# The normed input's tiles at another spacing, with wider shift columns and a smaller descriptor memory

## The chip, the cores and the metric

One core of one Trainium2 chip. The metric is the device time in microseconds of one launch; the median of 3 runs before the change is 2902.47 us (2901.33 to 2911.04).

## The reference, cut to what matters

Two transformer blocks run after one another on a sequence of 256 tokens with 1024 features, in fp32. Each block has two layers, and each layer has the same frame: a modulated norm and an FFN, a modulated norm and a token mixer, a modulated norm and a second FFN.

```python
def modulate(x, gain, shift, scale):
    return rms_norm(x, gain) * (1.0 + scale[:, None]) + shift[:, None]

def swiglu(h, w1, w3, w2):          # D_FF = 2816
    return (jax.nn.silu(h @ w1) * (h @ w3)) @ w2

h = modulate(x, norm_ffn1[l], sh1, sc1)
...
```

The mixers of the first block are a gated delta rule beside latent attention (`w_in` projects `h` to all of their inputs, and gates weigh their two outputs). In the second block the first layer mixes by a state-space scan, which also runs over a context sequence, and the second by window means. The second block runs the first FFN on the context as well, so there are nine FFNs. The output is the last norm of `x`.

## The kernel before

**Layout.** Activations are kept transposed: 128 partitions hold 128 features of a tile, and a row of 256 fp32 values (1024 bytes) holds the tokens. `x` has `KD` = 8 such tiles, an FFN's hidden state `u` has `FT` = 22. `h`, the normed and modulated input of a stage, has 8.

**Three passes.** Every large product keeps fp32 accuracy by splitting both operands into a rounded high part and a low part (fp32r): `three_pass` (lines 605 to 609) issues three matmuls into the same accumulator, high weights on the high input, low weights on the high input, high weights on the low input. The weights are the stationary operand (128 columns), the input's tile is the moving operand (256 columns). So `h` exists as `h_hi` and `h_lo`, and likewise `u`, `oa`, `ob`, `y`, `gy`.

**Weight stream.** All weights come in 852 units of eight 128x128 tiles (512 KB) in the order of use. SyncE loads a unit into one of 8 slots of `raw` (`load_units`, line 583), ScalarE rounds it into `w_hi` (`split_hi`, line 558), VectorE subtracts to get `w_lo` in the place of `raw` (`split_lo`, line 570), and TensorE multiplies a unit once `lo_ready` says so. The slot is free again when `unit_done` counts the unit. Beside this, the matrices that yield shift, scale and gate come as 328 rows of 512 KB, loaded by ScalarE's queue and reduced on VectorE (`ada_dot`, line 647).

**An FFN** (`ffn_tensor`, line 1005). In its first half 44 units, 22 for each of two matrices, are multiplied with the 8 tiles of `h`: 24 matmuls a unit. ScalarE and VectorE turn each pair of results into a tile of `u`. In its second half 22 units are multiplied with the 22 tiles of `u`, 66 matmuls for each of the 8 output tiles. The other stages use `h` in the same way: `project_tensor` (line 1278), `gates` (line 2367, where units on `oa`, `ob` and `h` take turns), `ssd_in` (line 2564) and `mix` (line 2802).

**Folded norms.** Seven of the nine FFNs begin before their norm's factor is known. `fold_high` and `fold_low` (lines 824 to 847) scale `x` into the `h` tiles without the factor, and the first four units multiply these. So that the shift can be added after the factor, each tile of `h_hi` and `h_lo` has `PAD` = 2 more columns behind its 256, which hold the shift (lines 706 to 711), and those four units stream 258 columns (`TW`; `folded_start`, lines 963 to 980). VectorE multiplies their products, 258 columns wide, by `length`, the factors with ones behind them (line 1189); the column behind the products is then the shift's share (lines 1111, 1197). The true `h` tiles are written over the others as soon as these are used (lines 1104, 1204). All other matmuls take columns 0 to 255 of each tile.

**What sets the order.** Each engine has its own program, written out stage by stage, and waits on counting semaphores; nothing is reordered at run time. TensorE runs the matmuls of a stage unit by unit.

**Where the change lies.** Lines 30, 31 (`PAD`, `TW`), 381, 382 (the two arrays of `h`), 385 and 460 (`length`, `fold_out`, which are `TW` wide) and 3472. `h_hi[:, k]` is `fold_hi[:, k, 0:T]`, so the distance between two tiles is the width of a row of `fold_hi`: 258 fp32 values, 1032 bytes. Allocation runs in the order of the code from address 0 of each partition, where the descriptor memory of the dynamic DMA takes 16 KB by default, and rounds each tensor up to 32 bytes. `over` (line 508) lays the tensors of the stages over one another behind the last fixed one.

Of the kernel before, what the change touches and what calls it, by code (L numbers as in the profile page):

```python
# [10 lines left out]
F32, F32R, I32 = mybir.dt.float32, mybir.dt.float32r, mybir.dt.int32  # L11
AX = mybir.AxisListType

P = 128
T = 256
D = 1024
KD = D // P
# [9 lines left out]
ADA_UNITS = 60  # L27
SQ_STEPS = 2 * (KD - 1) - 1
HEAD_SPLITS = (9, 11, 13)
PAD = 2  # L30
TW = T + PAD
SUM_AFTER, ROW_AFTER = 2, 4

HEADS = 8
# [334 lines left out]
class Program:  # L369
    def __init__(self, nc, ctx, stages, dram):  # L370
# [3 lines left out]
        sb = lambda name, shape, dt=F32: ctx.enter_context(nc.sbuf_tensor(name, shape, dt))  # L374
# [3 lines left out]
        self.ada_w = sb("ada_w", [P, ADA_SLOTS, D])  # L378
        self.ada_raw = sb("ada_raw", [P, self.n_ada])
        self.x = sb("x", [P, KD, T])  # L380
        self.fold_hi = sb("h_hi", [P, KD, TW], F32R)
        self.fold_lo = sb("h_lo", [P, KD, TW], F32R)
        self.h_hi = self.fold_hi[:, :, 0:T]
        self.h_lo = self.fold_lo[:, :, 0:T]
        self.length = sb("length", [P, TW])
        self.tmp = sb("tmp", [P, KD, T])
# [72 lines left out]
        self.y_lo = self.over("y_lo", 40960, [P, KD, T], F32R)  # L459
        self.fold_out = self.over("fold_out", 69760, [P, 4, TW])  # L460
        self.gate_t = self.over("gate_t", 64512, [P, 2, T])
# [228 lines left out]
def prep_vector(p, dve, st):  # L690
# [15 lines left out]
    if st.folds:  # L706
        shift = mod[:, 0].unsqueeze(2).broadcast_to([P, KD, PAD])
        v.tensor_scalar(p.fold_hi[:, :, T:TW], shift, 1.0, None, ALU.mult).then_inc(p.sem["mod_prep"], 1)
        dve.wait_ge(p.sem["mod_prep"], prep + st.n_vec + 1)
        v.tensor_tensor(p.fold_lo[:, :, T:TW], shift, p.fold_hi[:, :, T:TW].bitcast(F32), ALU.subtract).then_inc(  # L710
            p.sem["mod_prep"], 1)
# [2770 lines left out]
```

## Time and profile before

| What | Value |
|---|---|
| Median of 3 runs | 2902.47 us |
| Least and most | 2901.33 and 2911.04 us |
| Profiled execution: span from its first to its last instruction (the profile gives no other time of it) | 2906.7 us |
| TensorE busy | 2789.1 us, 96% |
| VectorE busy | 2289.3 us, 79% |
| ScalarE busy | 1500.2 us, 52% |
| GpSimd busy | 443.7 us, 15% |
| DMA, mean over the span | 218 GB/s |

PE is TensorE's matmuls and PEld its weight loads, DVE is VectorE, ACT ScalarE, POOL GpSimd, SP SyncE. A matmul's time runs from its start to its modelled end; matmuls are pipelined, so that two or three are in flight at once and a mean duration is longer than the distance from one start to the next. L607 is line 607 of the kernel. A row of the timeline begins with the start and the duration in us.

### The profile page before, as it was taken

The numbers are of one execution on the slowest core, as the hardware profiler recorded it, in microseconds if no ns is written. First come the engines' busy times: TensorE is split into PE (matmuls) and PEld (weight loads), VectorE is DVE, ScalarE is ACT, GpSimd is POOL, SyncE is SP. The second block draws the span as 40 slices with busy tenths as digits, with TensorE's granted clock in tenths as the row PEclk, the third lists the DMA queues.
The fourth block names the chain that finished last, engine by engine and source line by source line (L and its number), as shares of the span: only waits on it lengthen the run. The fifth ranks groups of instructions, "written<-read, shape, count | busy, mean of one in ns | idle before, by whom it ended". The sixth has DMA issues, their size and how long they took to land.

```text
span 2906.7 us, 62065 instructions
## 1 busy us (share of the span) xinstructions
PE 2789.1 (96%) x24636; PEld 2707.0 (93%) x24636; DVE 2289.3 (79%) x3726; ACT 1500.2 (52%) x2555; POOL 443.7 (15%) x487
## 2 busy tenths in 40 slices
PE   5999989999999998999999999999999999999998
PEld 5999978999999998789999998899987999999998
DVE  7999766679978786666898898798877889777654
ACT  3435655564454475554545446544776644544642
POOL 0015012010110210200004011201036101102102
PEclk9999999999999999999999999999999999999999
DMA  8996403458968752135797894488421589676453
GB/s 337 348 361 208 150 17 117 142 184 329 357 233 286 237 174 81 66 110 188 263 337 255 304 335 163 146 327 338 161 94 66 181 302 343 225 274 211 137 183 129
DMA packets 173162, 632.28 MB, mean 218 GB/s; under 512 B 19216, under 2 KB 19600, under 8 KB 172560
## 3 DMA queue, kind: packets, MB, share of 16 engines
q1 hardware_dynamic: 124128, 450.82, 43.8%
q10 hardware_dynamic: 48816, 178.41, 17.4%
q8 instruction: 154, 2.52, 0.3%
q14 instruction: 64, 0.52, 0.1%
HBM read 628.10 MB, written 1.05 MB: 216 GB/s over the span
## 4 chain that ended last, share of the span: by engine, by line
PE 82%; DVE 10%; ACT 4%; issue 1%; DMA 1%; POOL 0%; ACTq 0%; DVEq 0%; SPq 0%; POOLq 0%
PE psum L607 24%; PE psum L609 24%; PE psum L608 24%; DVE w_lo L577 3%; DVE qkv L1448 1%; ACT w_hi L565 1%; DVE xl L2730 1%; PE psum L2828 1%; PE psum L2848 1%; PE psum L1829 1%; PE psum L2842 1%; DVE ada_w L650 1%; PE psum L623 1%; DMA raw<-stream_dram 1%; ACT sm L2325 1%
## 5 line engine op out<-in xcount | busy, mean ns | idle before, releaser
L607 PE MATMUL psum<-h_hi,w_hi 128*128 128x256 f32 (+1 forms) x4464 | 1265.1, 283 | 3.8 <-DVE w_lo L577 1.6
L608 PE MATMUL psum<-h_hi,w_lo 128*128 128x256 f32 (+1 forms) x4464 | 1258.5, 282 | 0.0
L609 PE MATMUL psum<-h_lo,w_hi 128*128 128x256 f32 (+1 forms) x4464 | 1256.6, 281 | 0.0
L577 DVE TENSOR_TENSOR w_lo<-raw,w_hi 128x1024 fp32r<-128x1024 f32 x852 | 1072.2, 1262 | 152.3 <-ACT w_hi L565 151.0
L565 ACT ACTIVATE w_hi<-raw 128x1024 fp32r<-128x1024 f32 x852 | 876.1, 1055 | 363.7 <-DMA raw<-stream_dram 181.7
L607 PEld LDWEIGHTS psum<-h_hi,w_hi 128*128 128x128 f32 x4464 | 847.1, 190 | 12.8 <-DVE h_lo L1204 5.2
L609 PEld LDWEIGHTS psum<-h_lo,w_hi 128*128 128x128 f32 x4464 | 845.6, 189 | 0.0
L608 PEld LDWEIGHTS psum<-h_hi,w_lo 128*128 128x128 f32 x4464 | 844.4, 189 | 0.8 <-issue 0.7
L607 PE MATMUL psum<-u_hi,w_hi 128*128 128x256 f32 x1584 | 442.6, 279 | 1.0 <-ACT length L1161 1.0
L609 PE MATMUL psum<-u_lo,w_hi 128*128 128x256 f32 x1584 | 442.4, 279 | 0.0
L608 PE MATMUL psum<-u_hi,w_lo 128*128 128x256 f32 x1584 | 442.4, 279 | 0.0
L650 DVE CUSTOM_DVE_ANT_0 ada_w<-ada_w,tmp 128x1024 f32<-128x1024 f32 x312 | 388.0, 1259 | 1.4 <-ACT tmp L657 1.3
L1141 ACT ACTIVATE gate<-psum 128x256 f32<-128x256 f32 x180 | 69.1, 384 | 528.7 <-PE psum L609 527.0
L608 PEld LDWEIGHTS psum<-u_hi,w_lo 128*128 128x128 f32 x1584 | 301.1, 190 | 0.0
L607 PEld LDWEIGHTS psum<-u_hi,w_hi 128*128 128x128 f32 x1584 | 297.4, 188 | 1.2 <-ACT length L1161 1.2
L609 PEld LDWEIGHTS psum<-u_lo,w_hi 128*128 128x128 f32 x1584 | 297.9, 188 | 0.0
L757 POOL TENSOR_TENSOR tmp<-x 128x256 f32<-128x256 f32 x63 | 71.9, 1145 | 1149.3 <-DVE x L1264 1132.2
L1242 DVE TENSOR_TENSOR mid<-gate,psum 128x256 f32<-128x256 f32 x180 | 75.9, 422 | 164.7 <-ACT gate L1141 162.8
L1183 DVE TENSOR_TENSOR u_lo<-mid,u_hi 128x256 fp32r<-128x256 f32 x194 | 87.1, 449 | 6.2
L1448 DVE SCALAR_TENSOR_TENSOR qkv<-conv_in,par,qkv 128x256 f32<-128x256 f32 x144 | 81.3, 566 | 9.2 <-ACT conv_in L1368 5.8
L761 POOL TENSOR_TENSOR tmp<-tmp 128x256 f32<-128x256 f32 x60 | 82.5, 1376 | 4.7
L751 POOL TENSOR_TENSOR tmp<-tmp 128x256 f32<-128x256 f32 x24 | 20.4, 852 | 359.2 <-ACT tmp L836 357.5
(456 smaller groups left out, 3554.9 us busy)
## 6 DMA issues: line engine op xcount, KB each, us to landing
raw<-stream_dram SPq DMA_DIRECT2D x852, 512.0 KB, 4.2
ada_w<-ada_dram ACTq DMA_DIRECT2D x328, 512.0 KB, 5.3
tmp<-c_dram ACTq DMA_DIRECT2D x8, 512.0 KB, 4.1
x<-x_dram SPq DMA_DIRECT2D x1, 1024.0 KB, 10.1
ctx_x<-ctx_dram ACTq DMA_DIRECT2D x1, 1024.0 KB, 4.8
means<-means_dram ACTq DMA_DIRECT2D x1, 1024.0 KB, 5.2
out_dram<-tmp SPq DMA_DIRECT2D x4, 256.0 KB, 2.4
const<-const_dram SPq DMA_DIRECT2D x1, 785.0 KB, 13.4
```

Of the source, the lines that this page charges most:

```text
L565: p.nc.scalar.activation(p.w_hi[:, slot].rearrange("p k m -> p (k m)"), p.raw[:, slot], ACT.Copy).then_inc(p.sem["hi_ready"], 1)
L577: p.nc.vector.tensor_tensor(p.w_lo[:, slot].rearrange("p k m -> p (k m)"), p.raw[:, slot], p.w_hi[:, slot].rearrange("p k m -> p (k m)").b ...
L607: mm(out, p.w_hi[:, slot, k], hi, start=start, stop=False, skip_group_check=skip)
L608: mm(out, p.w_lo[:, slot, k], hi, start=False, stop=False, skip_group_check=skip)
L609: return mm(out, p.w_hi[:, slot, k], lo, start=False, stop=stop, skip_group_check=skip)
L650: p.nc.vector.tensor_tensor_reduce(p.ada_w[:, slot], p.ada_w[:, slot], row, 1.0, 0.0, ALU.mult, ALU.add, p.ada_raw[:, s : s + 1]).then_inc ...
L757: p.nc.gpsimd.tensor_tensor(to, x[:, m], x[:, m], mult).then_inc(p.sem["sq_ready"], 1)
L761: p.nc.gpsimd.tensor_tensor(p.sq_sum, p.sq_sum, to, ALU.add).then_inc(p.sem["sq_ready"], 1)
L1141: nc.scalar.activation(gate_of(p, st, t), p.psum[:, up_bank(st, t), 0:T], ACT.Silu).then_inc(p.sem["gate_act"], 1)
L1183: nc.vector.tensor_tensor(p.u_lo[:, low_tile(st, t)], mid_of(p, st, t), p.u_hi[:, t].bitcast(F32), ALU.subtract).then_inc(p.sem["mid_ready ...
L1242: nc.vector.tensor_tensor(mid_of(p, st, t), gate_of(p, st, t), p.psum[:, up_bank(st, t), T : 2 * T], ALU.mult).then_inc(p.sem["mid_step"], 1)
L1448: nc.vector.scalar_tensor_tensor(out, src[:, j : j + T], w[:, t, j : j + 1], out, ALU.mult, ALU.add).then_inc(p.sem["conv_step" if j < 2 e ...
```

## The change

The constant `PAD` becomes 4, so that 260 columns are streamed where 258 were. The rows of the two arrays become 384 values wide, 1536 bytes, whatever `TW` is. The two arrays take 12,288 bytes of a partition each in place of 8,256. The descriptor memory becomes 4 KB.

```diff
-PAD = 2
+PAD = 4
 TW = T + PAD
+ROW = 384
...
-        self.fold_hi = sb("h_hi", [P, KD, TW], F32R)
-        self.fold_lo = sb("h_lo", [P, KD, TW], F32R)
+        self.fold_hi = sb("h_hi", [P, KD, ROW], F32R)
+        self.fold_lo = sb("h_lo", [P, KD, ROW], F32R)
...
-    nc = bacc.Bacc("TRN2", target_bir_lowering=False, num_devices=1)
+    nc = bacc.Bacc("TRN2", target_bir_lowering=False, num_devices=1, dynamic_dma_scratch_size=4096)
```

No instruction is added, removed or moved. The operands of those that use the shift columns are wider, and addresses differ.

## Rows read from the trace of the kernel before

**Rows 1.** The page: span, busy time of TensorE, chain by engine and by line.

```profile
span 2906.7 us, 62065 instructions
...
PE 2789.1 (96%) x24636; PEld 2707.0 (93%) x24636; DVE 2289.3 (79%) x3726; ACT 1500.2 (52%) x2555; POOL 443.7 (15%) x487
...
PE 82%; DVE 10%; ACT 4%; issue 1%; DMA 1%; POOL 0%; ACTq 0%; DVEq 0%; SPq 0%; POOLq 0%
PE psum L607 24%; PE psum L609 24%; PE psum L608 24%; DVE w_lo L577 3%; DVE qkv L1448 1%; ACT w_hi L565 1%; DVE xl L2730 1%; PE psum L2828 1%; PE psum L2848 1%; PE psum L1829 1%; PE psum L2842 1%; DVE ada_w L650 1%; PE psum L623 1%; DMA raw<-stream_dram 1%; ACT sm L2325 1%
```

**Rows 2.** Groups by line and shape, line 607; lines 608, 609 have its counts. Columns: busy us, mean ns.

```profile
L607 PE MATMUL psum<-h_hi,w_hi 128*128 128x256 f32 x4240 | 1199.4, 283 | 3.3 <-DVE w_lo L577 1.6 <-DVE h_lo L1204 1.1 <-DVE h_lo L2722 0.2
...
L607 PE MATMUL psum<-u_hi,w_hi 128*128 128x256 f32 x1584 | 442.6, 279 | 1.0 <-ACT length L1161 1.0
...
L607 PE MATMUL psum<-h_hi,w_hi 128*128 128x258 f32 x224 | 65.7, 293 | 0.5 <-DVE h_lo L844 0.5
...
L607 PE MATMUL psum<-oa_hi,w_hi 128*128 128x256 f32 x128 | 37.1, 290 | 0.0
L607 PE MATMUL psum<-gy_hi,w_hi 128*128 128x256 f32 x128 | 37.0, 289 | 1.2 <-DVE gy_lo L3042 1.2
...
L607 PE MATMUL psum<-ob_hi,w_hi 128*128 128x256 f32 x128 | 35.7, 279 | 0.0
...
L607 PE MATMUL psum<-y_hi,w_hi 128*128 128x256 f32 x128 | 35.6, 278 | 0.0
```

**Rows 3.** Timeline of TensorE: two rows each of three stretches, 336 matmuls apart.

```profile
700.21 0.28 PE L607 MATMUL psum<-h_hi,w_hi 128*128 128x256 f32 x1
...
739.97 0.28 PE L607 MATMUL psum<-h_hi,w_hi 128*128 128x256 f32 x1
...
760.03 0.28 PE L607 MATMUL psum<-u_hi,w_hi 128*128 128x256 f32 x1
...
798.11 0.28 PE L607 MATMUL psum<-u_hi,w_hi 128*128 128x256 f32 x1
...
1520.02 0.28 PE L607 MATMUL psum<-u_hi,w_hi 128*128 128x256 f32 x1
...
1559.60 0.28 PE L607 MATMUL psum<-u_hi,w_hi 128*128 128x256 f32 x1
```

**Rows 4.** Windows, one FFN's first half. Busy (instructions) of PE, PEld, DVE, ACT, POOL; PEclk, DMA share, GB/s.

```profile
60.00:160.00 100.00, 100.00 (x848) 100.00 (x847) 94.26 (x150) 41.11 (x52) 0.00 (x0) 1.00 0.92 345
```

**Rows 5.** Windows: second halves of two FFNs, then `y` of the second layer, then `gy`.

```profile
175.00:225.00 50.00, 50.00 (x427) 50.00 (x426) 49.21 (x62) 19.97 (x19) 17.09 (x11) 1.00 0.99 369
755.00:805.00 50.00, 50.00 (x443) 50.00 (x443) 49.15 (x65) 24.18 (x28) 13.48 (x13) 1.00 0.95 356
1345.00:1373.00 28.00, 28.00 (x241) 28.00 (x240) 19.62 (x32) 15.05 (x20) 1.39 (x2) 1.00 0.57 187
2260.00:2296.00 36.00, 36.00 (x315) 35.54 (x314) 29.79 (x51) 22.11 (x33) 0.00 (x0) 1.00 0.55 184
```

**Rows 6.** Timeline of TensorE: first matmul of four units in a row, 24 matmuls each.

```profile
581.73 0.28 PE L607 MATMUL psum<-h_hi,w_hi 128*128 128x256 f32 x1
...
584.57 0.28 PE L607 MATMUL psum<-oa_hi,w_hi 128*128 128x256 f32 x1
...
587.31 0.28 PE L607 MATMUL psum<-ob_hi,w_hi 128*128 128x256 f32 x1
...
590.03 0.28 PE L607 MATMUL psum<-oa_hi,w_hi 128*128 128x256 f32 x1
```

**Rows 7.** Writes of the shift columns; products of 258 columns. Columns: ns least/median/most.

```profile
L708 DVE TENSOR_SCALAR h_hi<-mod x7: 166/168/171, 597.7 to 2685.1; 128x16 fp32r<-128x16 f32 x7
...
L1189 DVE TENSOR_TENSOR fold_out<-psum,length x28: 406/410/416, 628.0 to 2722.8; 128x258 f32<-128x258 f32 x28
```

**Rows 8.** The page: DMA queues, packets, MB, share of 16 engines.

```profile
q1 hardware_dynamic: 124128, 450.82, 43.8%
q10 hardware_dynamic: 48816, 178.41, 17.4%
q8 instruction: 154, 2.52, 0.3%
q14 instruction: 64, 0.52, 0.1%
```

## The prediction

> **What bounds the kernel now.** I read the page first, for the engine that is full and for the chain that ended last [rows 1]. TensorE is busy 2789.1 of 2906.7 us, and lines 607, 608 and 609, the three matmuls of `three_pass`, are 24% of the span each on the chain: 72%, some 2,093 us. A saving per matmul is therefore a saving of time, and the question is what the time from one matmul to the next depends on. The groups by line and shape [rows 2] give the counts: on each of the three lines 4,240 matmuls stream a tile of the normed input (`h`, 256 columns), 224 stream it with the shift columns (258), 1,584 stream the hidden tiles of an FFN (`u`), and four times 128 stream `oa`, `ob`, `y` and `gy`. The means there, 283 and 279 ns, are no spacing: matmuls overlap. So I took starts from the timeline, two rows that lie 336 matmuls apart, for three undisturbed stretches [rows 3]: `h` takes 39.76 us, 118.3 ns a matmul; `u` in one FFN 38.08 us, 113.3 ns; `u` in another FFN 39.58 us, 117.8 ns. I call these the `h` beat, the fast beat and the slow beat.
>
> Which stretch has which beat is seen in the windows. In the first half of all nine FFNs, where only `h` streams, 100 us hold 848 matmuls [rows 4], shown there for the first FFN; the others have 847 or 848 per 100 us, or as many in proportion. That is 118.3 ns each once the two or three that were in flight at the window's start are taken off. None of the nine differs. In the second halves, where only `u` streams, 50 us hold either 427 (slow) or 443 (fast) [rows 5]: three FFNs fast, five slow, and one that starts fast and becomes slow after the short matmuls of another norm stand between. The other long stretches on tiles 1024 bytes apart are `y` (one layer slow, 241 in 28 us, the other fast) and `gy` (fast, 315 in 36 us) [rows 5]. The granted clock is 1.00, the 2.4 GHz level, in every row of rows 4 and 5, so neither the clock nor its throttle tells the beats apart. The beat also does not come from the stage: in one stage an `h` unit of 24 matmuls takes 2.84 us, the `oa` unit straight after it 2.74 and the `ob` unit after that 2.72 [rows 6]. With the same weights, banks and waits, what differs is the moving tile. `u`, `oa`, `ob`, `y` and `gy` lie 1024 bytes apart, `h` 1032, so seven of eight `h` tiles start on another offset against a 64-byte grid than the first one. That is my reading: tiles that all have one offset fall into the fast or the slow beat and stay in it until something breaks the stream; tiles with eight offsets never settle and pay 118.3.
>
> **The change, part by part.** *Spacing 1536.* All eight tiles get one offset. At the fast beat an `h` matmul saves 5.0 ns, at the slow one 0.5. There are 3 x 4,240 = 12,720 of them: 63.6 us if all are fast, 6.8 if all are slow. How many will be fast I can only take from the tiles that have one offset now: of the 12 long stretches of rows 5 five are fast, one half so. Rows 6 show that a beat passes from tensor to tensor while nothing breaks the stream, so an FFN's second half should now inherit the beat of its first. I take half fast: 12,720 x (0.5 x 5.0 + 0.5 x 0.53) = 35.2 us. `u` goes from a third fast to a half: a sixth of 4,752 x 4.46 ns = 3.5 us.
>
> What of this reaches the end: the three lines issue 3 x 6,560 = 19,680 matmuls [rows 2], at 117.8 ns 2,318 us, and 2,093 us of that are on the chain [rows 1], nine tenths. The rest is behind VectorE and ScalarE. So 0.9 x 38.7 = 34.8 us.
>
> What is late next: in the first FFN VectorE is busy 49.21 of 50 us and the DMA engines have a share of 0.99 at 369 GB/s, with `u` at the slow beat [rows 5]. There a faster beat may be lost to loads; but another FFN ran fast at 356 GB/s with VectorE at 49.15 of 50 [rows 5], so I take nothing off for the others, and less than 5 us (1,056 x 5.0 ns) for this one.
>
> *Four shift columns for two.* The 672 matmuls of 258 columns get two more. At 118.3 / 256 = 0.46 ns a column that is 0.6 us, on the path. The two VectorE writes of the columns handle 32 elements for 16: 168 ns now [rows 7], at most doubled, 14 x 0.17 = 2.4 us; nothing waits for them, and I take 0.2. The four products of 258 columns per folded FFN take 410 ns [rows 7]; two columns in 258 are 3 ns, 28 times 0.1 us.
>
> *Descriptor memory.* The queues that move data are of the hardware kind and hold nearly all bytes [rows 8]; the kernel issues its loads from SyncE and ScalarE and none from GpSimd. I cost it at nothing. No row shows the memory at work, so the bounds are no gain and, if the first FFN's loads at share 0.99 became 2% slower, some 3 us over its 170 us. It also moves every tensor by a whole number of 64 bytes, which by the allocations leaves `u`'s offset as it is.
>
> The sum: 34.8 less 0.8 is 34 us. Against the profiled execution 2906.7 - 34 = 2872.7; its span is 4.2 us (0.15%) above the median of the runs, and the page gives no more of its time than the span. Against the median: 2902.5 - 34 = 2868.
>
> The Trainium skill speaks against the change (SBUF — State Buffer, Specifications (TRN2)): memory is read in 16-byte lines, at full bandwidth as long as each line is hit at least twice. Streaming fp32 hits a line twice even where a tile starts eight bytes into one, so by that rule 1032 and 1536 would stream alike and the sum would be +0.8 us; it is rival A below. The trace agrees only in part: all nine `h` halves miss both beats of the other tiles.
>
> **The rivals.** *A. Spacing does not set the beat* (something else in the `h` stages does, such as reading one tile for every output). For it: the slow beat is only 0.5 ns from the `h` beat. Against: rows 6, one stage and three beats. Time 2902.5 + 0.8 = 2903. Chance 0.08.
>
> *B. One offset, but always the slow beat*, because the start of every FFN with its staggered waits breaks it. For it: seven of 12 stretches are slow or become so. Against: five are not. 0.9 x 6.8 = 6 us gained, 2897. If `u` inherits the slow beat as well, a third of 4,752 x 4.46 = 7 us is lost again: 2903. Chance 0.09.
>
> *C. Slower: the one offset is a bad one.* By the allocations, in steps of 32 bytes, `h` starts 32 bytes past a multiple of 64 and `u` on one. If that offset has a third beat, as far above the slow one as that is above the fast one (4.46 ns), 122.3 ns, then 12,720 x 4.0 x 0.9 = 46 us are lost: 2948. Every `h` matmul pays, from the first FFN on. It decides from 0.8 ns above the present beat (12,720 x 0.9 x 0.8 = 9 us). Against it: the first of the eight tiles has that very offset today, and one tile in eight at 122 would have to be made up by the others. Chance 0.06.
>
> **How the numbers follow.** The forecast, a mixture of beats, has 0.77. If all `h` and all `u` are fast it is 0.9 x (63.6 + 14.1) = 70 us, 2832; if only a fifth is fast, 0.9 x (6.8 + 11.4 - 2.8) = 14 us, 2889. About 0.3% (8.7 us) is what a measurement of this kernel can tell from no change, and the forecast lies beyond it: faster 0.77, same 0.17 (A and B), slower 0.06 (C). The range reaches from all fast, 2832, to just short of no change, 2900; outside lie A, half of B and C, 0.19 together. How many stretches are fast may change from run to run; the spread of the three runs, 10 us, is that of some four halves of an FFN (528 x 4.46 ns = 2.4 us each).
>
> **What would show it.** Right: in the first halves of FFNs 100 us hold either some 850 or some 885 matmuls, no longer 848 throughout; second halves have the beat of the first half before them; lines 607 to 609 lose time, VectorE and the loads keep theirs, with a higher share. Wrong: 848 everywhere (A), 851 everywhere (B), fewer than 848 (C), or fast beats with new idle time in front of line 607 for `w_lo`, where the loads took the gain.

## The result, and the profile after

The changed kernel takes 2888.35 us, the median of 4 runs (2880.11 to 2891.84); the kernel before, run beside it, 2903.45 (2901.33 to 2911.04). The ratio is 0.9942 [0.9922, 0.9963]: faster by 0.6%, 15.1 us, where 34 were forecast. Measured once more on another occasion (below, the run of the changed kernel again) the ratio was 0.9970 [0.9955, 0.9985], medians of 10 and 21 runs. Both say faster; how much differs by 7 us, and why is part of the finding.

The profiled execution spans 2885.2 us, 21.5 less than before's. The page's rows that answer to [rows 1, 8] (line numbers are one higher than before):

```profile
span 2885.2 us, 62065 instructions
...
PE 2765.3 (96%) x24636; PEld 2682.3 (93%) x24636; DVE 2289.4 (79%) x3726; ACT 1499.6 (52%) x2555; POOL 447.3 (16%) x487
...
q1 hardware_dynamic: 124128, 450.82, 44.0%
...
PE 81%; DVE 11%; ACT 5%; issue 1%; DMA 1%; POOL 0%; ACTq 0%; DVEq 0%; SPq 0%; POOLq 0%
```

TensorE lost 23.8 us of busy time at the same count of instructions. VectorE and ScalarE kept theirs within 0.6 us, the queues their packets and bytes. So the gain lies in the time from one matmul to the next and nowhere else. The windows show it, those that answer to [rows 4, 5] first (columns as there: window, its length, then busy and count of PE, PEld, DVE, ACT, POOL, then granted clock, DMA share, GB/s):

```profile
60.00:160.00 100.00, 100.00 (x860) 100.00 (x859) 94.97 (x154) 42.80 (x54) 0.00 (x0) 1.00 0.94 350
175.00:225.00 50.00, 50.00 (x443) 50.00 (x443) 49.71 (x63) 20.14 (x20) 17.10 (x11) 1.00 0.98 373
745.00:795.00 50.00, 50.00 (x427) 50.00 (x426) 49.15 (x68) 21.88 (x25) 12.15 (x11) 1.00 0.97 362
2245.00:2281.00 36.00, 36.00 (x306) 35.54 (x305) 29.25 (x45) 22.49 (x33) 2.22 (x3) 1.00 0.54 182
...
637.00:727.00 90.00, 90.00 (x766) 90.00 (x765) 79.28 (x127) 38.92 (x49) 0.00 (x0) 1.00 0.88 320
826.00:916.00 90.00, 90.00 (x774) 90.00 (x773) 70.92 (x112) 39.13 (x49) 0.00 (x0) 1.00 0.79 280
2306.00:2396.00 90.00, 90.00 (x773) 90.00 (x773) 77.52 (x123) 39.02 (x49) 0.00 (x0) 1.00 0.86 314
2413.00:2453.00 40.00, 40.00 (x342) 40.00 (x341) 39.45 (x56) 17.54 (x20) 10.12 (x9) 1.00 0.97 359
2819.00:2859.00 40.00, 40.00 (x355) 40.00 (x354) 23.48 (x23) 16.67 (x17) 13.06 (x9) 1.00 0.56 185
```

Such a count is read as a beat by taking off the 2.4 or so matmuls in flight at the window's left edge: 90 us / (774 - 2.4) = 116.6 ns. The first FFN's first half now holds 860 matmuls in 100 us where 848 stood [rows 4]: 116.6 ns. Of the nine first halves six hold 773 or 774 in 90 us (FFNs 1, 3, 5, 7, 8, 9), and three hold 766 or 767 (2, 4, 6): 117.8 ns, the slow beat known from before. None reaches the 885 per 100 us, 113.3 ns, that the forecast expected of half of them. The second halves are at the fast or the slow beat as they were [rows 5], four of nine fast where before three were and one in part. In this profile seven of the nine are fast behind a half at 116.7 or slow behind one at 117.8, but a second half does not simply take the beat of the half before it: FFN 7 goes from 773 in 90 us (116.7) to 342 in 40 us (117.8), FFN 9 to 355 (113.3). The last of the four rows is `gy`, which was not moved either: fast before, 306 in 36 us now, since it turns from the fast to the slow beat on the way.

Starts in the timeline say the same without the edge: two rows 336 matmuls apart as in [rows 3], then the units of the stage of [rows 6].

```profile
577.20 0.28 PE L608 MATMUL psum<-h_hi,w_hi 128*128 128x256 f32 x1
...
580.01 0.28 PE L608 MATMUL psum<-oa_hi,w_hi 128*128 128x256 f32 x1
...
582.73 0.28 PE L608 MATMUL psum<-ob_hi,w_hi 128*128 128x256 f32 x1
...
829.89 0.28 PE L608 MATMUL psum<-h_hi,w_hi 128*128 128x256 f32 x1
...
869.09 0.28 PE L608 MATMUL psum<-h_hi,w_hi 128*128 128x256 f32 x1
```

39.20 us for 336 is 116.7 ns a matmul, a beat that no tile of the kernel before had. And with the fast beat on both sides of it an `h` unit still takes 2.81 us to the 2.72 of `oa`: `h` has a beat of its own, lower than it was (2.84), but not the one of the other tiles.

The groups by line and shape answer to [rows 2], the shift columns' writes and products to [rows 7]:

```profile
L608 PE MATMUL psum<-h_hi,w_hi 128*128 128x256 f32 x4240 | 1193.9, 282 | 4.1 <-DVE w_lo L578 1.7 <-DVE h_lo L1205 1.2 <-DVE h_lo L2723 0.5
...
L608 PE MATMUL psum<-h_hi,w_hi 128*128 128x260 f32 x224 | 65.7, 293 | 0.5 <-DVE h_lo L845 0.5
...
L709 DVE TENSOR_SCALAR h_hi<-mod x7: 173/175/175, 593.2 to 2666.4; 128x32 fp32r<-128x32 f32 x7
...
L1190 DVE TENSOR_TENSOR fold_out<-psum,length x28: 410/414/428, 622.6 to 2704.7; 128x260 f32<-128x260 f32 x28
```

The two more shift columns cost next to nothing: the write 175 ns for 168, the product 414 for 410, and the matmuls with shift columns have the mean they had, 293 ns. There is no new idle time ahead of the matmuls: 4.1 us in front of line 608 for `h`, 1.7 of it for `w_lo`; it was 3.3 and 1.6.

**Where the 15 to 21 us come from.** Over all undisturbed stretches the mean `h` beat went from 118.36 to 117.03 ns, the `u` beat from 116.26 to 115.88. With the prediction's nine tenths for the share on the chain: 1.33 x 12,720 x 0.9 = 15.2 us and 0.38 x 4,752 x 0.9 = 1.6 us, 16.8 together, between the difference of the medians (15.1) and that of the spans (21.5). Nearly all of it is `h`. What `u` gave is luck of this execution: in experiment 11, the same kernel, `u` averages 117.27, slower than before.

### The profile page after: what moved, and what is told of

It reads as the page before. It is cut to its first block, busy times and chain, and to the rows that moved or that the text cites. A ratio compares the mean times of both kernels' runs of the same rounds, so it can differ in the third digit from the quotient of the medians.

```text
span 2885.2 us, 62065 instructions
## 1 busy us (share of the span) xinstructions
PE 2765.3 (96%) x24636; PEld 2682.3 (93%) x24636; DVE 2289.4 (79%) x3726; ACT 1499.6 (52%) x2555; POOL 447.3 (16%) x487
## 3 DMA queue, kind: packets, MB, share of 16 engines
q10 hardware_dynamic: 48816, 178.41, 17.4%
## 4 chain that ended last, share of the span: by engine, by line
PE 81%; DVE 11%; ACT 5%; issue 1%; DMA 1%; POOL 0%; ACTq 0%; DVEq 0%; SPq 0%; POOLq 0%
PE psum L608 23%; PE psum L610 23%; PE psum L609 23%; DVE w_lo L578 4%; DVE qkv L1449 1%; DVE ada_w L651 1%; ACT w_hi L566 1%; DVE xl L2731 1%; PE psum L2829 1%; PE psum L1830 1%; DMA raw<-stream_dram 1%; PE psum L2849 1%; PE psum L2843 1%; PE psum L624 1%; ACT sm L2326 1%
## 5 line engine op out<-in xcount | busy, mean ns | idle before, releaser
L762 POOL TENSOR_TENSOR tmp<-tmp 128x256 f32<-128x256 f32 x60 | 82.8, 1381 | 4.7
L2930 POOL TENSOR_TENSOR tmp<-bc,g_exp 128x256 f32<-128x256 f32 x64 | 55.4, 886 | 131.1 <-ACT g_exp L2891 96.0
```

The source lines that it names most:

```text
L762: p.nc.gpsimd.tensor_tensor(p.sq_sum, p.sq_sum, to, ALU.add).then_inc(p.sem["sq_ready"], 1)
```

## The experiments

What is disputed is what sets the beat. In the quoted expectations OFFSET is the theory that the place of the streamed tile on some grid sets it, SPACING that the distance between tiles does, STAGE that something else in the `h` stages does, ABSOLUTE that the place is counted from address 0 and not from the weights, PAD and MEMORY that the shift columns or the descriptor memory do, LEAD and CHANCE that what ran just before, or nothing that repeats, picks one of two beats at one place. The edits move tensors by a few bytes with an unused tensor in front of them; unless said otherwise they are made to the changed kernel and leave every instruction as it is. **Place** means, from here on, a streamed tile's start, modulo 128 bytes, counted from the start of the weights' tiles. In the changed kernel `h` has place 32 and `u`, which shares its place with `y`, `gy`, `oa` and `ob`, place 64. In the kernel before, the eight tiles of `h_hi` had eight places, 32, 40 and so on to 88. Those of `h_lo`, whose array begins 8,256 bytes (64 past a multiple of 128) further on, had the eight others, 96 to 120 and 0 to 24, so that the prediction's eight offsets are those of the high part alone.

**1. `h` at place 64, and `u` with it moved to 0.**

```diff
+        self.gap0 = sb("gap0", [P, 8])
         self.fold_hi = sb("h_hi", [P, KD, ROW], F32R)
...
+        self.gap1 = sb("gap1", [P, 8])
         self.length = sb("length", [P, TW])
```

> The changed kernel with 32 unused bytes ahead of the two arrays of h and 32 behind them: h starts on a multiple of 64 bytes, as u does; the distance of its tiles stays 1536. Theory OFFSET (where a tile starts against a 64-byte grid sets its fast beat: 113.3 ns on the grid, 116.7 ns 32 bytes past it; the slow beat is 117.8 on both): the long stretches on h are at 113.3 or 117.8 and none at 116.7; with two thirds of them fast 0.9 x 12,720 x 0.66 x 3.3 ns = 25 us less than the changed kernel, some 2863 us. Theory SPACING (1536 bytes, no multiple of 1024, costs the 3.3 ns): 116.7 or 117.8 as in the changed kernel, some 2888 us. Theory STAGE (the stages that read h cannot go faster than 116.7 whatever the address): the same, 2888 us.

Measured: 2905.18 us (2893.26 to 2911.06), ratio 0.9997 [0.9979, 1.0015]. The whole gain is gone. Windows of a first half, its second half, and the one first half that ran otherwise:

```profile
639.00:729.00 90.00, 90.00 (x766) 90.00 (x766) 79.30 (x126) 39.25 (x49) 0.00 (x0) 1.00 0.88 322
747.00:787.00 40.00, 40.00 (x339) 40.00 (x339) 39.52 (x58) 17.29 (x19) 7.96 (x8) 1.00 0.92 348
1589.00:1677.00 88.00, 88.00 (x779) 88.00 (x779) 82.39 (x128) 39.27 (x49) 10.94 (x11) 1.00 0.87 323
```

`h` now has exactly the two beats that `u` had at place 64: 766 in 90 us is 117.8 ns, 779 in 88 is 113.3. So STAGE falls: `h` can run at the fast beat in its own stage. SPACING falls with it, since the tiles still lie 1536 bytes apart. And `u`, moved to place 0, has neither beat; 339 in 40 us is 118.7 ns, in every second half, in `y` and in `gy`. The time was missed: 25 us less than the changed kernel was expected, from `h` fast in two thirds of its stretches, and it was in one of nine; and nothing was set down for `u` at a place worse than both, though the prediction's rival C had allowed for such a place.

**2. `u` at place 96, `h` left at 32.** Only `gap1` of the first experiment.

> The changed kernel with 32 unused bytes behind the two arrays of h: u, oa, ob, y and gy now start 32 bytes past a multiple of 64, as h does. OFFSET: no stretch on u, y or gy at 113.3; they are at 116.7 or 117.8, and with half of them fast 0.9 x 4,752 x 0.5 x 3.3 ns = 7 us more than the changed kernel, some 2895 us. SPACING and STAGE: u keeps 113.3 or 117.8, some 2888 us.

Measured: 2911.19 us (2905.13 to 2918.9), ratio 1.0023 [1.0008, 1.0037], slower than before.

```profile
645.00:735.00 90.00, 90.00 (x773) 90.00 (x773) 79.72 (x128) 39.04 (x49) 0.00 (x0) 1.00 0.90 325
752.00:792.00 40.00, 40.00 (x336) 40.00 (x335) 39.52 (x57) 17.41 (x19) 7.93 (x8) 1.00 0.93 341
```

`h`, not moved, keeps 116.7 ns (773). `u` has 120.0 (336 in 40 us) in all nine second halves. With a 64-byte grid places 32 and 96 would be the same one; they aren't: 116.7 or 117.8 against 120.0.

**3. The descriptor memory alone**, in the kernel before.

```diff
-    nc = bacc.Bacc("TRN2", target_bir_lowering=False, num_devices=1)
+    nc = bacc.Bacc("TRN2", target_bir_lowering=False, num_devices=1, dynamic_dma_scratch_size=4096)
```

> The kernel before with 4 KB of descriptor memory, nothing else: every address is 12,288 bytes lower, a multiple of 64. OFFSET, SPACING and STAGE: h keeps its beat of 118.3 ns, loads keep their 4.2 us to landing, no difference in time (some 2903 us). If the memory were a part of the gain, up to 15 us less; if it held the loads back, a higher share of the DMA engines in the first FFN and more time.

Measured: 2906.61 us (2895.28 to 2909.17), ratio 0.9999 [0.9989, 1.0010]. The `h` beat is that of before, 118.3 ns. The memory is worth nothing that these runs can tell, and the shift of all tensors by 12,288 bytes, a multiple of 128, isn't either.

**4. Tiles 1088 bytes apart.** Eight tiles that alternate between places 32 and 96 (the descriptor memory back at its default).

```diff
-ROW = 384
+ROW = 272
```

> The changed kernel with tiles 1088 bytes apart (17 times 64) in place of 1536, and 16 KB of descriptor memory again; h starts 32 bytes past a multiple of 64, as in the changed kernel. OFFSET: h at 116.7 or 117.8, the time of the changed kernel, some 2888 us; neither 1536 nor the smaller memory is needed. SPACING: a beat of its own, other than 116.7, as 1088 is no more a multiple of 1024 or 512 than 1032 is: up to the 118.3 of before, 2903 us. STAGE: 116.7, 2888 us.

Measured: 2918.93 us (2913.79 to 2919.72), ratio 1.0044 [1.0027, 1.0061].

```profile
639.00:729.00 90.00, 90.00 (x759) 90.00 (x758) 78.48 (x125) 38.09 (x49) 0.00 (x0) 1.00 0.87 319
748.00:788.00 40.00, 40.00 (x342) 40.00 (x341) 39.53 (x57) 17.29 (x19) 7.76 (x8) 1.00 0.95 356
```

759 in 90 us is 118.9 ns; over all stretches 118.87. The mean of 117.78, the slower beat of place 32, and 120.0, the beat of place 96, is 118.89. So tiles at two places took the mean of the two in total, and the spacing needs no price of its own. That each tile pays the price of its own place is not shown: from each start to the next, averaged by tile over the last 36 units of the longest `h` stretches, the tiles at place 32 take 119.6 ns and those at 96 118.2. By the 64-byte grid of the expectation the beats would have been those of the changed kernel, at 2888 us. `u`, not moved, was at the slow beat in all nine second halves here.

**5. `h` and `u` both at place 64.** As the first, with `[P, 24]` for `gap1`, so that `u` comes back to its place.

> The changed kernel with 32 unused bytes ahead of the arrays of h and 96 behind them, so that h and u both start 64 bytes past a multiple of 128; the weights start on one. Theory OFFSET-128 (the distance from the moving tile to a multiple of 128 bytes, counted from where the weights start, sets the beats: 64 gives 113.3 or 117.8 ns, 32 gives 116.7 or 117.8, 0 gives 118.7, 96 gives 120.0): h at 113.3 or 117.8, u back at 113.3 or 117.8. With as few fast stretches on h as when it lay there first (one in nine), u a third to a half fast: 0.9 x (12,720 x 1.0 + 4,752 x 0.2) = 12 us under the kernel before, 2893 us; with half of them fast 2868. Rival SHIFT (u was slowed by something else that a move of 64 bytes does, not by its place in 128): u stays at 118.7, 2900 us or more.

Measured: 2891.9 us (2889.88 to 2898.88), ratio 0.9972 [0.9958, 0.9986].

```profile
640.00:730.00 90.00, 90.00 (x767) 90.00 (x766) 79.28 (x127) 39.06 (x49) 0.00 (x0) 1.00 0.87 323
748.00:788.00 40.00, 40.00 (x355) 40.00 (x355) 39.52 (x58) 17.31 (x19) 8.15 (x8) 1.00 0.97 361
1394.00:1484.00 90.00, 90.00 (x797) 90.00 (x796) 79.80 (x128) 39.47 (x50) 0.00 (x0) 1.00 0.88 323
1498.00:1538.00 40.00, 40.00 (x342) 40.00 (x341) 39.36 (x56) 17.30 (x19) 9.51 (x9) 1.00 0.96 353
```

`h` has the fast beat, 797 in 90 us, in two of nine first halves (FFNs 4 and 7), and the slow one, 767, in seven. `u` is at 113.3 or 117.8 again: what it lost in the first experiment it lost by its own place. Although both tensors now have one place, the beat does not pass from a first half to its second: FFN 2 goes from 767 in 90 us to 355 in 40 us (slow to fast), FFN 4 from 797 to 342 (fast to slow), and five of the nine change so. This is the kernel that the forecast's term describes, tiles at the place of the fast beat, and it gains no more than the change, since `h` seldom takes that beat.

**6. `h` at place 96, `u` at 64.** Gaps of `[P, 16]` in both places. By now the rule had numbers: 118.7 at place 0, 116.7 or 117.8 at 32, 113.3 or 117.8 at 64, 120.0 at 96.

> The changed kernel with 64 unused bytes ahead of the arrays of h and 64 behind them: h starts 96 bytes past a multiple of 128, u stays at 64. OFFSET-128: every stretch on h at 120.0 ns, as u was at 96; 0.9 x 12,720 x (120.0 - 118.3) = 19 us over the kernel before, some 2924 us. A theory in which only 16-byte or 64-byte lines count: 116.7 or 117.8 as in the changed kernel, which lies 32 bytes past a multiple of 64 as well, some 2888 us.

Measured: 2906.25 us (2902.84 to 2909.11), ratio 1.0016 [1.0007, 1.0026].

```profile
640.00:730.00 90.00, 90.00 (x752) 90.00 (x751) 77.62 (x124) 37.26 (x48) 0.00 (x0) 1.00 0.85 317
750.00:790.00 40.00, 40.00 (x356) 40.00 (x355) 39.52 (x57) 17.30 (x19) 7.80 (x8) 1.00 0.95 354
```

752 in 90 us is the 120.0 ns asked for, in all nine first halves. The time came out 18 us below the sum in the expectation, and the second row shows the main reason: `u`, not touched, was at the fast beat in all nine second halves, and so were `y` and `gy`. Against a mean of 116.26 that gives back 2.9 x 4,752 x 0.9 = 12 us.

**7. The weights moved by 64 bytes, all else left where it is.**

```diff
+        self.gap_w = sb("gap_w", [P, 16])
         self.w_lo = self.over("w_lo", 0, [P, SLOTS, UNIT, P], F32R)
...
         self.w_hi = sb("w_hi", [P, SLOTS, UNIT, P], F32R)
+        self.gap_a = sb("gap_a", [P, 16])
```

> The changed kernel with 64 unused bytes ahead of the two arrays of weights and 64 behind them: the weights start 64 bytes past a multiple of 128, h and u stay at 32 and 64. OFFSET-128 as counted from the weights: h is now 96 from them, u 0: h at 120.0 and u at 118.7 ns everywhere, some 0.9 x (12,720 x 1.7 + 4,752 x 2.4) = 30 us over the kernel before, 2935 us. Rival ABSOLUTE (the tile's own place in 128 bytes counts, wherever the weights lie): beats as in the changed kernel, 116.7 or 117.8 and 113.3 or 117.8, some 2888 us.

Measured: 2935.15 us (2933.24 to 2940.21), ratio 1.0119 [1.0102, 1.0136].

```profile
644.00:734.00 90.00, 90.00 (x752) 90.00 (x751) 77.60 (x124) 37.58 (x48) 0.00 (x0) 1.00 0.86 316
754.00:794.00 40.00, 40.00 (x339) 40.00 (x338) 39.52 (x58) 17.29 (x19) 8.13 (x8) 1.00 0.94 347
```

`h` and `u` keep their addresses modulo 128, and both beats change: `h` from 116.7 or 117.8 to 120.0 (752), `u` from 113.3 or 117.8 to 118.7 (339), everywhere. Counted from the weights, `h` went from place 32 to 96 and `u` from 64 to 0, and these are the beats of those places. ABSOLUTE falls; the time too was the one expected (2935).

**8. Two shift columns again** (`PAD = 2`), the rows still 1536 bytes apart.

> The changed kernel with two shift columns in place of four, so that the spacing and the memory alone are changed. OFFSET-128: h at 116.7 or 117.8, the time of the changed kernel within a microsecond of the 672 matmuls' 0.6, apart from which stretches are fast: some 2888 us. If the width of 260 mattered (a start of the stage that leads into the fast beat), fewer stretches at 116.7 and up to 10 us more.

Measured: 2891.83 us (2886.34 to 2896.13), ratio 0.9958 [0.9942, 0.9975]. `h` is at 116.7 in eight of nine first halves (774 in 90 us), `u` at the fast beat once. It lies between the two measurements of the change: the shift columns have no part in it.

**9 and 10. A step ahead of `u`.** In the sixth experiment all `u` ran fast behind matmuls at place 96, in the fourth all `u` ran slow. To see whether the last matmul before a half picks its beat, the last of the eight `h` tiles was put at place 96, the others at 64 like `u`: in experiment 9 both parts of it, in 10 its low part alone, which every group of 24 matmuls streams last. `Tiles` adds the bytes to the last tile's columns; the shift columns are written in two parts, four writes for two.

```diff
+        at = self.at if i[1] == KD - 1 else 0
...
-        self.fold_lo = sb("h_lo", [P, KD, ROW], F32R)
...
+        self.gap_h = sb("gap_h", [P, 8])
...
+        self.fold_lo = Tiles(sb("h_lo", [P, KD, ROW], F32R), 8)
...
+        self.gap_l = sb("gap_l", [P, 24])
```

> The kernel with h and u both at 64, but the last of the eight h tiles (high and low part) 32 bytes further, at 96; the shift columns are then written in four parts. It asks which of the two beats that a place allows is taken. Theory LEAD (what ran just before decides: where every h tile lay at 96, all second halves of FFNs took 113.3): the three matmuls at 96 at the end of each unit throw the stream into the fast beat each time, and u always starts after them; h units take 21 x 113.3 + 3 x 120 + some 15 ns = 2.75 us, 115 ns a matmul, and all stretches on u are at 113.3. 0.9 x (12,720 x (118.3 - 115) + 4,752 x 2.9) = 50 us under the kernel before, some 2850 us. Rival CHANCE (the beat is settled by the waits at the start of a stage): h units at 117.8 with three slower matmuls, 118.1 on average, u half fast as before, 2900 us.

> The same with the low part of the last h tile alone at 96: one matmul in 24 instead of three. LEAD, if one is enough: h units take 23 x 113.3 + 120 + some 15 ns, 114.2 ns a matmul, u all at 113.3, some 2840 us. LEAD, if one is not enough, and CHANCE: h units at 117.8 to 118, u mixed, 2895 us.

Measured: experiment 9 2898.9 us (2895.18 to 2907.36), ratio 0.9997 [0.9980, 1.0013]; experiment 10 2886.2 (2884.86 to 2889.22), 0.9945 [0.9927, 0.9963]. Of the tenth a second half that follows `h` directly, and the one second half in which another norm's short matmuls stand in between:

```profile
746.00:786.00 40.00, 40.00 (x356) 40.00 (x355) 39.52 (x58) 17.16 (x19) 7.72 (x7) 1.00 0.96 359
1703.00:1743.00 40.00, 40.00 (x342) 40.00 (x342) 32.33 (x37) 16.01 (x16) 14.27 (x11) 1.00 0.84 298
```

In the tenth all eight halves of the first kind were fast and the ninth slow, which speaks for LEAD; in the ninth seven of nine were fast. On `h` LEAD failed: it asked for 114.2 and 115 ns and for 2840 and 2850 us, and `h` took 117.95 and 118.06 ns on average, what CHANCE asked for. And the last matmul's place alone does not pick the beat: in the fourth experiment, too, the last tile of `h` lies at place 96 (32 + 7 x 1088 = 7648, and 7648 is 59 x 128 + 96), and `u` behind it was slow nine times of nine. The times of the two differ by 13 us and their beats by 4 (see the table); that stays unexplained, and of the ninth only the beats are used.

**11. The changed kernel again**, beside 9 and 10 on the same chip.

> The changed kernel as it is, once more, on the chip of the two others. All theories: stretches on h at 116.7 or 117.8, about two thirds at 116.7, though not the same ones as in the first profile if the start of a stage settles it; some 2888 us, 0.994 of the kernel before.

Measured: 2895.37 us (2888.65 to 2901.34), ratio 0.9970 [0.9955, 0.9985].

```profile
636.00:726.00 90.00, 90.00 (x767) 90.00 (x766) 79.31 (x126) 38.91 (x50) 0.00 (x0) 1.00 0.88 322
744.00:784.00 40.00, 40.00 (x342) 40.00 (x341) 39.52 (x56) 17.03 (x19) 7.71 (x7) 1.00 0.93 340
826.00:916.00 90.00, 90.00 (x774) 90.00 (x774) 70.91 (x111) 39.18 (x49) 0.00 (x0) 1.00 0.79 281
```

The same beats at the same places, another choice among them: `h` at 116.7 in six of nine first halves as before, `u` fast in one second half (FFN 1), where four were in the first profile. The three fewer are worth 3 x 528 x 4.45 = 7 us, and its span is 9.0 us longer (2894.2). So the two profiled executions of the change differ mostly by which beat `u` took.

**12. Place 32 kept, one lead matmul at place 96.** The changed kernel with a copy of the last low `h` tile at place 96 that only the very last matmul of an FFN's first half streams. It costs 13 more VectorE instructions.

```diff
+        self.gap0 = sb("gap0", [P, 16])
+        self.h_lead = sb("h_lead", [P, T], F32R)
+        self.gap1 = sb("gap1", [P, 16])
...
+                last = isinstance(g, int) and (g, c, b, k) == (FT // 4, FT % 4 - 1, 1, UNIT - 1)
...
-                                 p.h_hi[:, k], p.h_lo[:, k], k == 0, k == UNIT - 1)
+                                 p.h_hi[:, k], p.h_lead[:] if last else p.h_lo[:, k], k == 0, k == UNIT - 1)
```

> The changed kernel with a copy of the low part of the last h tile at 96, which VectorE writes beside the tile (nine more writes of 0.43 to 0.48 us, in a place where VectorE has other work waiting) and which only the very last matmul of an FFN's first half reads. LEAD: all second halves start at 113.3, those of the FFN with a norm in between at least until then; stretches on h as in the changed kernel, 116.7 or 117.8. Against the changed kernel 0.9 x 4,752 x (117.3 or 115.9, its two means on u, less 113.5) = 10 to 16 us less, 0.990 to 0.992 of the kernel before; with every stretch on h at 116.7 some 2870 us. CHANCE: u mixed as in the changed kernel, 0.994 to 0.997.

Measured: 2884.62 us (2877.58 to 2890.59), ratio 0.9931 [0.9907, 0.9954].

```profile
635.00:725.00 90.00, 90.00 (x774) 90.00 (x773) 79.46 (x128) 39.18 (x49) 0.00 (x0) 1.00 0.89 326
742.00:782.00 40.00, 40.00 (x355) 40.00 (x354) 39.52 (x56) 17.26 (x19) 7.71 (x7) 1.00 0.96 356
928.00:968.00 40.00, 40.00 (x342) 40.00 (x341) 34.03 (x40) 16.76 (x16) 12.77 (x9) 1.00 0.87 302
```

`u` is fast in six of nine second halves (355 in 40 us) and slow in FFNs 3, 4 and 7 (342). One lead matmul at place 96 does not settle it, as the fourth experiment's nine slow halves had already said. That what streams before a half takes part is supported by experiments 6 and 10 and not shown. `h` was at 116.7 in all nine first halves, three more than in the two profiles of the change, and no run shows why. The kernel has the lowest ratio of all; its interval lies below that of experiment 11 and overlaps that of the change's first measurement, so that it beats the kernel before is shown, and that it beats the changed one is not.

**The runs side by side.** Beats are means over all long undisturbed stretches of the profiled execution, in ns. "By beats" is 0.9 x (12,720 x the change of the `h` beat + 4,752 x that of the `u` beat), against 118.36 and 116.26; where `y`, `gy`, `oa` and `ob` all left the place 64 (1, 2, 7), their 1,536 matmuls are added with the beat of the new place against 114.1, the mean of theirs before (`y` 115.6, `gy` 113.4, `oa` 2.74 us / 24, `ob` 2.72 / 24). "Measured" is the difference of the medians; the ratios above come with their intervals from the runs and are not quotients of the medians.

| Run | `h` place, beat | `u` place, beat | by beats, us | measured, us |
|---|---|---|---|---|
| the change | 32: 117.03 | 64: 115.88 | -17 | -15.1 |
| 11, the change again | 32: 117.05 | 64: 117.27 | -11 | -8.2 |
| 1 | 64: 117.42 | 0: 118.66 | +6 | 0.0 |
| 2 | 32: 116.94 | 96: 120.0 | +8 | +6.0 |
| 3 | sixteen: 118.34 | 64: 114.88 | -6 | +1.4 |
| 4 | 32, 96: 118.87 | 64: 117.78 | +12 | +13.7 |
| 5 | 64: 116.82 | 64: 116.26 | -18 | -9.2 |
| 6 | 96: 119.99 | 64: 113.36 | +6 | +5.2 |
| 7 | 96: 120.0 | 0: 118.67 | +35 | +34.1 |
| 8 | 32: 116.86 | 64: 117.27 | -13 | -9.2 |
| 9 | 64, one at 96: 118.06 | 64: 114.37 | -12 | -4.7 |
| 10 | 64, one at 96: 117.95 | 64: 113.74 | -16 | -17.4 |
| 12 | 32: 116.73 | 64: 114.87 | -25 | -18.7 |

In 2, 4, 6 and 7, where all of `u` has one beat, sum and measurement agree within 2 us, in 1 within 6. Elsewhere the profile is one execution of several in which `u` may choose otherwise, and up to 9 us stand between them: `u` can be worth 4,752 x 4.45 x 0.9 = 19 us between all slow and all fast.

## Why the prediction was right, and where it failed

**Right: what bounds the kernel.** A saving per matmul came out as time, with nothing late behind it: TensorE lost 23.8 us of busy time and the span 21.5. VectorE and the loads took nothing back, not even in the first FFN, where a fast second half ran at a DMA share of 0.98 and 373 GB/s (443 in 50 us) beside VectorE at 49.71 of 50. That stretch was the one I had doubted.

**Right: the stage is not what makes `h` slow**, and rival A falls: the tiles' addresses alone move `h` between 113.3 and 120.0 ns (experiments 5 and 6). They do so at one spacing, 1536; the spacing counts only by the places that it gives. The prediction cited the Trainium skill for rival A (SBUF — State Buffer, Specifications (TRN2)), that memory is read in 16-byte lines at full bandwidth as long as each line is hit twice; by it places that are all multiples of 32 would be alike. They are not here: 116.9 ns at 32 and 120.0 at 96 on average. The measurement decides against reading that rule as the whole of it.

**Wrong: the fast beat of `h`.** The step that failed is "At the fast beat an `h` matmul saves 5.0 ns". It took the fast beat of `u`, 113.3, for `h` as well. At its new place `h` has a faster beat of 116.67, which saves 1.7 ns. The share that I chose, half, was not what failed: six of nine first halves took the faster beat. With 113.3 in six of nine and 117.78 in three, the mean saving would have been 3.5 ns and the `h` term 3.5 x 12,720 x 0.9 = 40 us; with the true beats it was 15.2. The forecast's 2868 is 20 us under the median mostly for this reason (0.9 x 35.2 = 31.7 us forecast for `h`, 15.2 in its place), and 2888.35 lies in the range only because the range reached almost to no change.

**Wrong behind it: the grid.** "Tiles that all have one offset fall into the fast or the slow beat" holds at one place of four. Place 0 has 118.7, place 96 has 120.0, and the grid is 128 bytes, counted from the weights (experiment 7, the one move of the weights that was tried), not 64 bytes: `u` moved by 64 bytes lost its beats (experiment 1), moved by 128 it kept them (experiments 5 and 6). In the kernel before all tiles with one place happened to have place 64, so its trace could not show that there are others. Rival C came nearest to this: a constant offset can be a bad one, which at 120.0 costs 0.9 x 12,720 x 1.6 = 19 us. Its place was wrong (96, not 32) and its price, 122.3, too high. Why before's sixteen places, eight of each part, cost 118.36 stays open: two places took their mean in total (experiment 4), but no run put `h` alone at a place that is no multiple of 32, and "tiles with eight offsets never settle" was not tested.

**Wrong: a second half inherits the beat of the first.** FFNs 7 and 8 of the changed kernel go from 116.7 to 117.8, FFN 9 from 116.7 to 113.3. A change of place is not needed for that: in experiment 5 `h` and `u` have one place, and five of nine FFNs change between the fast and the slow beat there, in both directions. That rows 6 showed a beat passing from `oa` to `ob` does not carry over to an FFN's halves; why, no run shows.

**Right, and small:** the descriptor memory at nothing (0.9999 alone), the writes of four shift columns at 7 ns each more and their products at 4, well inside the bounds.

**Open:** what picks one of two beats at places 32 and 64. Nine slow of nine in experiment 4 and nine fast of nine in 6 speak against chance alone, and with experiment 10 they suggest that what streams just before takes part; the place of the last matmul does not decide it (experiments 4 and 12), and a rule that foretells each half isn't among the results.

## What to carry to other kernels

Where TensorE bounds a kernel with a weight load for each matmul, look at the starts of its matmuls per operand, not at the mean durations, and check the moving tile's address against the weights' modulo 128 bytes: here places alone made the difference between 0.9958 and 1.0119 of the time of the kernel before (experiments 8 and 7), with no instruction added or removed. A constant place is not in itself a gain; the place has to be measured, and every later allocation moves with an inserted tensor, so the other operands have to be pinned beside it. A number taken from another operand is a guess for this one, not its price.

## What was not expected of the hardware

- At 256 fp32r columns, with a weight load of 128 columns for each matmul, a matmul takes 118.7 ns at place 0, 116.7 or 117.8 at 32, 113.3 or 117.8 at 64 and 120.0 at 96, all at a granted clock of 1.00 in the windows above.
- The place counts from the weights: moving the weights alone by 64 bytes took the changed kernel from 0.9942 or 0.9970 of the time before to 1.0119 (experiment 7). The Trainium skill (TensorE: Matmul & The Clock Gate, Step-by-step: what each phase is for) says that the weight load and the moving operand have independent read ports, so that loading the next weights takes no bandwidth from the running matmul. No row here shows the ports; what experiment 7 shows is that the time of this stream depends on where the two operands lie to one another. How the two reads get in each other's way is not shown.
- Two beats exist at one and the same place, and a stretch of hundreds of matmuls, once settled, keeps its beat while nothing stands between. That fits the spread of the runs, which was not profiled run by run: the first experiment's ten, where `h` has two beats, lie between 2893 and 2911 us; the sixth's ten, where `h` and `u` each showed one beat throughout, between 2903 and 2909.
